# Hybrid decoder block on one core: the 42 expert passes in another order, and two of three parts of the modulation summed by VectorE

## The chip, the cores and the metric

The kernel is one program on one core of a Trainium2 chip, in float32 but for the selection matrices of the expert passes. The metric is the device time of one execution in microseconds (us), lower is better. TensorE (PE) multiplies and transposes, VectorE (DVE) and ScalarE (ACT) work on its results, GpSimd (POOL) works on tables and issues the indirect transfers, SyncE (SP) issues most of the loads from device memory.

## The reference

```python
ada = silu(c) @ w_ada + b_ada                 # 1024 -> 6 x 1024
shift1, scale1, gate1, shift2, scale2, gate2 = split(ada, 6)
u = modulate(h, norm1_g, shift1, scale1)      # rms_norm(h) * g * (1 + scale) + shift
proj = u @ w_in                               # S5 input | q | k | v | indexer q, k, weights | gate_ssm | gate_attn
y_ssm = s5_mixer(...)                         # complex diagonal scan, GELU, GLU
y_attn = dsa_attention(...)                   # top 128 of the keys before each query, ALiBi
mixed = sigmoid(g_ssm) * (y_ssm @ w_proj_ssm) + sigmoid(g_attn) * (y_attn @ w_proj_attn)
h = h + gate1 * (mixed @ w_out)
u2 = modulate(h, norm2_g, shift2, scale2)
h = h + gate2 * moe_ffn(u2, ...)              # 64 experts of width 256, 8 per token, and a shared one
return rms_norm(h, norm_f_g)
```

512 tokens of 1024 numbers. A token goes to 8 of 64 experts, so the experts hold 4096 rows in all. On the reference's own inputs the experts hold, from the fullest down, 152, 150, 137, 133, 124, 111, 110, 106, 103, 100, 99, 96, 95, 95, 89 ... rows; the 30th holds 61, the 31st 60, the 57th 28, the last 12.

## The kernel before

**Modulation.** `w_ada` is loaded in twelve pieces A0 to A11 of 2 MB, four for each of three parts of 2048 columns: part 0 is shift1 and scale1, part 1 gate1 and shift2, part 2 scale2 and gate2. `ada_piece(n)` is eight matmuls of 512 columns on 32 columns of the array each (four of them side by side), with silu(c) spread over 32 columns as the weights; the sum of a part stays in bank `ps[5]`. `ada_row(part)` on VectorE adds the bias and leaves a row of 2048 numbers in four pieces of 512. `rows_of_part(part)` on SP stores parts 1 and 2 to device memory and loads them back spread over all partitions.

**Stream of weights.** All weights but the experts' go through three slots of 2 MB (`strm`), in the order of `stream_items()`, and SP's `load(g)` waits until the item that was in the slot before is used up. SP issues in program order, so an item that waits holds up those behind it.

**Order on TensorE.** It runs one program in a fixed order: the projection to the S5 input, the indexer's projection, then four quarters q of the S5 mixer (`s5_apply`) with the indexer's scores between them, q's projection, attention in the order of `steps_of_attention()` with projections of the gates as fillings, the GLU, the mixing (`branches`, `gates`), the output projection, the router. Pieces A4 to A11 stand between these: A4 before `s5_apply(0)`, A5 and A6 at the head of `s5_apply(1)` and `s5_apply(2)`, A7 after q's projection, A8 to A11 among the steps of attention ("A" steps). In `s5_apply(q)` the output y(q) needs: the rotated scan of VectorE, tables of GpSimd (`s5_tables`, which for quarter q + 1 start when y(q - 1) is copied out), and a Toeplitz block that ACT puts together by eight small transfers inside the core's memory (L993). Groups of matmuls go round five banks, and a group begins when the fifth before it has been taken out.

**Mixing.** For each d of eight, TensorE makes pa(d) and ps(d) (four matmuls each), VectorE multiplies both with the gates and adds them into `mixT`. Between d = 3 and d = 4 stand the four gate groups ga(4) to ga(7), eight matmuls each.

**Expert stage.** The router's counts sort the experts by the rows that they hold; rank 0 is the fullest. A pass works on 128 rows: gather of the rows by an indirect transfer from GpSimd (one pass ahead), transposes, gate and up products, SiLU, transposes, down product, scaling, indirect store by GpSimd. An expert's weights are three loads of 1 MB (gate, up, down). Five slots hold them; load n + 5 takes the slot of load n, its gate and up when the last pass that uses load n has made its gate and up product (`refill_gate_up`), its down after that pass's down product, which TensorE makes during the next pass (`refill_down`). `ORDER_OF_PASSES` is a string, a letter for each kind:

- F: one expert, 128 rows.
- H: a heavy expert, one pass of 128 rows, then a second pass in which its rest shares the 128 rows with another expert.
- Q: 96 rows of one expert, 32 of another.
- T: two passes, 96 rows each, and one light expert that gives 32 rows to both.
- D: two light experts, 64 rows each.

The first eight passes also hold a piece of the shared expert (`shared_down`). An expert with more rows than its passes hold gets further blocks of its own behind the last pass. Once the last pass is done, the rows of all experts are loaded back and summed for each token.

## Time and profile before

| | |
|---|---|
| time, median of three runs (lowest, highest) | 1194.95 us (1187.71, 1195.45) |
| the profiled execution's own time | 1196.4 us |
| its span, first to last instruction | 1194.7 us |
| mean granted clock of TensorE | 0.974 of full speed |
| PE / DVE / ACT / POOL busy | 94% / 44% / 15% / 20% of the span |
| moved by transfers | 323.45 MB, mean 271 GB/s |

Each column of the slices of the page is a fortieth of the span, some 30 us; a digit is the busy share in tenths. A row of a timeline gives start, duration, engine, line, operation, output and inputs, how many, and in brackets the idle time before it and what ended it. A row of the chain gives start, duration and what the chain ran through; a count there holds matmuls and weight loads. "SPq", "ACTq" and "POOLq" are the issuing of transfers.

### The profile page before, as it was taken

How to read it: one execution, taken by the hardware profiler on the slowest of the kernel's cores; microseconds unless marked ns; L12 is line 12 of the kernel's file. 1: busy time of each engine (PE TensorE's matmuls, PEld its weight loads, DVE VectorE, ACT ScalarE, POOL GpSimd, SP SyncE). 2: the span in 40 equal slices, each digit the busy share in tenths (PEclk: the TensorE clock that was granted, in tenths of full speed). 3: DMA queues.
4: the chain of work that ended last, by engine and by line, in shares of the span. 5: the costliest groups of instructions: out<-in, count | busy, mean ns of one | idle time of the engine just before them, and what ended most of it. 6: DMA issues, size and time to landing. Idle time of an engine off the chain costs nothing.

```text
span 1194.7 us, 14782 instructions
## 1 busy us (share of the span) xinstructions
PE 1121.6 (94%) x5570; PEld 493.7 (41%) x5571; DVE 528.6 (44%) x1143; ACT 180.4 (15%) x385; POOL 235.1 (20%) x256
## 2 busy tenths in 40 slices
PE   3899899989999999999799999999999999997997
PEld 1344555433333444445333434444443444333333
DVE  0386776986933202446343433333232332332237
ACT  6212322231213000121000000000000000000001
POOL 6857383100000000020012111112111111111100
PEclk9899888999999999999899999999999999998999
DMA  9860440451331422026999989999999999999887
GB/s 340 209 220 15 166 132 19 159 200 47 141 136 42 174 88 71 36 80 251 417 406 412 399 337 419 419 412 419 419 420 415 401 421 399 413 401 398 319 348 307
DMA packets 87336, 323.45 MB, mean 271 GB/s; under 512 B 29448, under 2 KB 32520, under 8 KB 57568
## 3 DMA queue, kind: packets, MB, share of 16 engines
q1 hardware_dynamic: 67376, 282.93, 60.0%
q0 software_dynamic: 13488, 36.23, 7.8%
q10 hardware_dynamic: 6400, 3.33, 1.1%
q8 instruction: 45, 0.74, 0.2%
q14 instruction: 27, 0.22, 0.1%
HBM read 305.53 MB, written 28.33 MB: 279 GB/s over the span
## 4 chain that ended last, share of the span: by engine, by line
PE 67%; DMA 22%; DVE 7%; issue 2%; ACT 1%; SPq 1%; ACTq 0%; DVEq 0%; POOLq 0%
PE ps L1692 19%; PE ps L2076 11%; DMA ring<-in_w_exp_up 6%; PE ps L2043 6%; PE ps L2105 6%; DMA XT<-u_rows,idx 6%; PE ps L1665 5%; PE ps L1951 5%; DMA ADA<-in_w_exp_down 3%; PE ps L1812 2%; DMA ring<-in_w_ada 2%; DMA ADA<-in_w_exp_up 2%; PE ps L2087 2%; PE ps L1987 2%; PE ps L1711 2%
## 5 line engine op out<-in xcount | busy, mean ns | idle before, releaser
L2076 PE MATMUL ps<-ring,XT 128*32 128x512 f32 (+1 forms) x1152 | 218.6, 610 | 10.2 <-DMA ADA<-in_w_exp_up 6.4
L1692 PE MATMUL ps<-uTs,ring 128*128 128x512 f32 (+1 forms) x416 | 185.5, 602 | 1.3 <-DVE sm L1300 1.3
L1506 DVE TENSOR_TENSOR uTs<-uTs,ps 128x256 f32<-128x256 f32 x44 | 18.5, 421 | 246.5 <-ACT uTs L1113 246.5
L850 POOL DMA_INDIRECT XT<-u_rows,idx x45 | 46.0, 1021 | 377.8 <-DVE idx L1495 348.7
L1692 PEld LDWEIGHTS ps<-uTs,ring 128*128 128x128 f32 (+1 forms) x416 | 77.9, 191 | 100.7 <-issue 100.2
L1556 DVE SCALAR_TENSOR_TENSOR uTs<-ps,gat,ADA 128x512 f32<-128x512 f32 x88 | 62.0, 746 | 112.5 <-PE ps L2105 77.9
L2105 PE MATMUL ps<-ring,uTs 128*32 128x512 f32 (+1 forms) x576 | 109.1, 596 | 2.7 <-DVE uTs L1510 2.3
L2076 PEld LDWEIGHTS ps<-ring,XT 128*32 128x32 f32 (+1 forms) x1152 | 63.4, 121 | 115.4 <-issue 113.1
L1113 ACT ACTIVATE uTs<-ps 128x256 f32<-128x256 f32 x44 | 16.9, 384 | 491.4 <-PE ps L2076 341.8
L2076 PE MATMUL ps<-ADA,XT 128*32 128x512 f32 (+1 forms) x320 | 86.6, 600 | 0.0
L2043 PE MATMUL ps<-ring,XT 128*128 128x512 f32 x192 | 84.4, 592 | 0.0
L856 POOL DMA_INDIRECT expert_rows<-uTs,adx x44 | 44.6, 1014 | 146.5 <-DVE uTs L1556 143.1
L1665 PEld LDWEIGHTS ps<-ident,XT 128*128 128x128 f32 x400 | 49.3, 188 | 46.4 <-DMA XT<-u_rows,idx 24.5
L1665 PE MATMUL ps<-ident,XT 128*128 128x128 f32 x400 | 57.0, 286 | 9.5 <-DMA XT<-u_rows,idx 7.8
L822 POOL DMA_DIRECT2D u_rows<-XT x4 | 2.5, 624 | 293.3 <-DVE XT L1391 293.3
L1951 PE MATMUL ps<-ring,UB 128*128 128x512 f32 x128 | 55.7, 593 | 0.0
L2043 PEld LDWEIGHTS ps<-ring,XT 128*128 128x128 f32 x192 | 35.7, 191 | 40.2 <-issue 40.2
L698 POOL TENSOR_TENSOR ring<-ring 128x512 f32<-128x512 f32 (+4 forms) x31 | 41.4, 1335 | 46.4 <-ACT UB L1004 25.7
L2105 PEld LDWEIGHTS ps<-ring,uTs 128*32 128x32 f32 (+1 forms) x576 | 29.9, 118 | 44.3 <-issue 42.9
L2087 PE MATMUL ps<-ring,uTs 128*128 128x512 f32 x96 | 44.3, 604 | 0.0
L2105 PE MATMUL ps<-ADA,uTs 128*32 128x512 f32 (+1 forms) x160 | 43.6, 596 | 0.0
L1692 PE MATMUL ps<-XT,ring 128*128 128x512 f32 x96 | 42.9, 594 | 0.6 <-DVE XT L1366 0.6
(359 smaller groups left out, 1385.9 us busy)
## 6 DMA issues: line engine op xcount, KB each, us to landing
ring<-in_w_exp_gate SPq DMA_DIRECT2D x52, 1024.0 KB, 13.9
ring<-in_w_exp_up SPq DMA_DIRECT2D x52, 1024.0 KB, 21.9
ring<-in_w_exp_down SPq DMA_DIRECT2D x52, 1024.0 KB, 22.4
ring<-in_w_ada SPq DMA_DIRECT2D x12, 2048.0 KB, 11.4
ring<-in_w_in SPq DMA_DIRECT2D x7, 2048.0 KB, 9.0
ADA<-in_w_exp_gate SPq DMA_DIRECT2D x12, 1024.0 KB, 14.8
ADA<-in_w_exp_up SPq DMA_DIRECT2D x12, 1024.0 KB, 22.0
ADA<-in_w_exp_down SPq DMA_DIRECT2D x12, 1024.0 KB, 23.5
```

Source lines behind the costliest of these rows:

```text
L698: link(E.tensor_tensor(o, x, y, op))
L850: E.indirect_dma_start(xg[par], None, U2D, bass.IndirectOffsetOnAxis(idx[:, col:col + 1], 0), bounds_check=SEQ - 1, oob_is_err=False).then ...
L856: E.indirect_dma_start(YD, bass.IndirectOffsetOnAxis(adx[:, col:col + 1], 0), y, None, bounds_check=SEQ * EK - 1, oob_is_err=False).then_i ...
L1556: ins = V.scalar_tensor_tensor(ye[par][:, c], ps[6 + n][:, :], gat[:, col:col + 1], GATE2[:, c], ALU.mult, ALU.mult)
L1665: return nc.tensor.transpose(o, i, ident[0:k, 0:k])
L1692: ins = mm(b[0:rows_, 0:cols], l, r, start=(k == 0), stop=(k == len(chunks) - 1))
L1711: ins = mm(ps[5][32 * q:32 * (q + 1), :], col, w[:, k, 512 * q:512 * (q + 1)], start=(j == 0 and k == 0), stop=(j == 3 and k == 1))
L1951: ins = mm(b[:, :], mixT[:, k, P * t:P * (t + 1)], w[n][:, k], start=(k == 0), stop=(k == KD - 1))
L2043: ins = mm(a3(ps[0][:, :], 2), xgT[par][:, k], wgu[r][:, k], start=(k == 0), stop=(k == KD - 1))
L2076: ins = mm(a3(ps[0][c, :], 2), xgT[par][:, k, c], wgu[r][:, k], start=(k == 0), stop=(k == KD - 1))
L2087: ins = mm(ps[6 + n][:, :], hTe[:, k], a3(wdn[r], 2)[:, k, 512 * n:512 * (n + 1)], start=(k == 0), stop=(k == 1))
L2105: ins = mm(ps[6 + n][c, :], hTe[:, k, c], a3(wdn[r], 2)[:, k, 512 * n:512 * (n + 1)], start=(k == 0), stop=(k == 1))
```

## The change

1. The order of passes is another string, with other shares of the ranks: 42 passes where there were 44. Ranks 1 to 3 give 128 rows and then 32 (kind H: the second pass is 96 rows of another expert and 32 of the rest), rank 0 has a new kind B (128, then 64 beside a light expert), seven Q instead of four, eight F instead of ten, eleven D instead of ten, four T instead of six. The rows that ranks can hold become 192, three of 160, eight of 128, eighteen of 96, 27 of 64, seven of 32; before they were four of 192, ten of 128, sixteen of 96, thirty of 64, four of 32.
2. Pieces A4 to A11 leave TensorE and the stream. GpSimd loads parts 1 and 2 in sixteen pieces of 1 MB into four places, two in `H`, two in `work`; VectorE multiplies each with its column of silu(c) and adds it up in `mod_sum`, between the steps of the mixing (one after d = 0, 1, 2, 4 and 5, nine after d = 3, two after d = 6). `modulation_part` sums over the partitions with four matmuls by ones: part 1 behind ga(6), part 2 in the first group of the output projection, before its last matmul. `rows_of_part(1)` moves on SP before the load of the second half of `w_out`, `rows_of_part(2)` behind it; x is read again by GpSimd. VectorE takes the factor of scale2 after the first tile's sums instead of before.
3. A3 is loaded into memory of its own (`apart`), so that it needn't wait for A0's slot; the biases of part 0 are loaded behind the four pieces. The stream's order and slots change with it.
4. The semaphores of the rows that are loaded back are those of the weights' slots; the waits are the same.

```diff
-HEAVY, WIDE, THIN = 4, 30, 4
+HEAVY, WIDE, THIN = 4, 30, 7
+FULL = 12
...
-ORDER_OF_PASSES = "QTDTFHDFTFFQFDFDQHDFFTDFDFHTTHDDDQ"
+ORDER_OF_PASSES = "DDFDFQFQTFDTFDQBDHDHQHQFTFDFQTDQDD"
...
+        elif kind == "B":
+            k = light.pop(0)
+            loads += [0, k]
+            passes += [((0, 0, 0, P),), ((0, P, 0, HALF), (k, 0, HALF, HALF))]
         elif kind == "H":
-            j, k = heavy.pop(0), light.pop(0)
+            j, k = heavy.pop(0), slim.pop(0)
             loads += [j, k]
-            passes += [((j, 0, 0, P),), ((j, P, 0, HALF), (k, 0, HALF, HALF))]
+            passes += [((j, 0, 0, P),), ((k, 0, 0, SLIM), (j, P, SLIM, QUARTER))]
...
-    o = [("A", n) for n in range(4)] + [("ssm", 0), ("misc", 0), ("A", 4), ("qi", 0), ("gs", 0), ("A", 5)]
-    o += [("A", 6), ("q", 0), ("A", 7), ("ga", 0), ("A", 8), ("A", 9), ("gs", 1)]
-    o += [("A", 10), ("A", 11), ("glu", 0), ("pp", 0), ("ga", 1), ("pp", 1)]
-    o += [("out", 0), ("out", 1), ("sh", 0), ("shd", 0)]
+    o = [("A", n) for n in range(4)] + [("ssm", 0), ("misc", 0), ("qi", 0), ("gs", 0), ("q", 0), ("ga", 0), ("glu", 0), ("gs", 1)]
+    o += [("pp", 0), ("pp", 1), ("ga", 1), ("out", 0), ("out", 1), ("sh", 0), ("shd", 0)]
...
+APART = 3
+STREAM_SLOT = [0, 1, 2, APART, 0, 1, 2, 0, 1, 2, 0, 1, 2, 1, 0, 2, 0, 1, 2]
+MOD_HOME = [0, 1, 2, 3, 0, 1, 2, 3, 0, 1, 2, 3, 2, 3, 2, 3]
+MOD_STEPS = {0: 1, 1: 1, 2: 1, 3: 9, 4: 1, 5: 1, 6: 2}
...
+        apart = [ADA[:, 0:2048], XT[:, 2048:4096]]
...
+        part_of_w = [Hw[:, 0:2048], Hw[:, 2048:4096], work[:, 0:2048], work[:, 2048:4096]]
+        mod_sum = XT[:, 2048:4096]
...
+            for n, home in enumerate(MOD_HOME):
+                used = [m for m in range(n) if MOD_HOME[m] == home]
+                if used:
+                    pool.wait_ge(S["mod_sum"], used[-1] + 1)
+                elif home < 2:
+                    pool.wait_ge(S["rotated"], NQ)
+                else:
+                    pool.wait_ge(S["y2_ok"], 4)
+                part, k = 1 + n // KD, n % KD
+                pool.dma_start(part_of_w[home], wada_k[:, k, 2048 * part:2048 * (part + 1)]).then_inc(mod_in[home], 16)
+                if n == 11:
+                    pool.wait_ge(S["mod_sum"], 10)
+                    pool.dma_start(H[:], a["x"][0].rearrange("(t p) d -> p t d", p=P)).then_inc(S["x_again"], 16)
...
+            def modulation_terms(n0, n1):
+
+                for n in range(n0, n1):
+                    part, k, home = 1 + n // KD, n % KD, MOD_HOME[n]
+                    dve.wait_ge(mod_in[home], 16 * MOD_HOME[:n + 1].count(home))
+                    if k == 0:
+                        if part > 1:
+                            ada_row(part - 1)
+                        ins = V.tensor_scalar(mod_sum, part_of_w[home], csil[:, k:k + 1], None, ALU.mult)
+                    else:
+                        ins = V.scalar_tensor_tensor(mod_sum, part_of_w[home], csil[:, k:k + 1], mod_sum, ALU.mult, ALU.add)
+                    signal(ins, "mod_sum", n + 1)
...
+            def modulation_part(part):
+
+                pe.wait_ge(S["ada_row"], part)
+                pe.wait_ge(S["mod_sum"], KD * part)
+                for q in range(4):
+                    ins = mm(ps[5][32 * q:32 * (q + 1), :], ones[:, 0:32], mod_sum[:, 512 * q:512 * (q + 1)], start=True, stop=True)
                 ins.then_inc(S["ada_sum"], 1)
...
-                if 1 <= q < 3:
-                    ada_piece(4 + q)
...
                 for d in range(4):
                     projection_t(name, 4 * half + d, w, P * d)
-
-            ada_piece(4)
+                    if d == 2:
+                        modulation_part(1)
...
             rows_out(early(("out", 0, 0)), 0, 0, 0, KD - 1)
+            modulation_part(2)
             pe.wait_ge(S["mixed"], KD)
```

## Rows read from the trace of the kernel before

**Rows 1.** The page: busy share of the transfers in forty slices.

```profile
DMA  9860440451331422026999989999999999999887
```

**Rows 2.** Timeline of TensorE from 115 to 344 us.

```profile
115.52 1.92 PE L1711 MATMUL ps<-ring,sm 128*32 128x512 f32 x16
...
132.67 0.44 PE L1779 MATMUL ps<-ring 128*64 128x128 f32 x4 [2.43 <-DMA ring<-ADA]
...
142.58 3.41 PE L1711 MATMUL ps<-ring,sm 128*32 128x512 f32 x16
...
168.68 3.64 PE L1711 MATMUL ps<-ring,sm 128*32 128x512 f32 x16
...
240.25 1.92 PE L1711 MATMUL ps<-ring,sm 128*32 128x512 f32 x16
...
264.99 1.13 PE L1898 MATMUL ps<-GB,ones 64*128 64x512 f32 x4 [1.30 <-DVE GB L1306]
...
340.00 3.64 PE L1711 MATMUL ps<-ring,sm 128*32 128x512 f32 x32
343.57 1.13 PE L1894 MATMUL ps<-XT,kT 64*128 64x512 f32 x4
...
384.41 3.70 PE L1692 MATMUL ps<-XT,ring 128*128 128x512 f32 x8 [0.61 <-DVE XT L1366]
...
463.48 41.36 PE L1951 MATMUL ps<-ring,UB 128*128 128x512 f32 x96
```

**Rows 3.** Timeline of SP's issues, 117 and 548 us.

```profile
117.50 0.89 SPq L478 DMA_DIRECT2D ring<-in_w_ada  x2
...
548.19 0.36 SPq L566 DMA_DIRECT2D ring<-in_w_exp_gate  x1
```

**Rows 4.** The chain of waits: at 120 us, then in the expert stage.

```profile
120.87 11.55 DMA ring<-ADA
...
686.69 7.02 PE ps L2076 x32
...
724.26 7.00 PE ps L2076 x64
...
736.21 7.00 PE ps L2076 x64
...
1133.33 7.07 PE ps L2076 x64
```

**Rows 5.** Windows: busy us of each engine, TensorE's clock, DMA share, GB/s.

```profile
280.00:328.00 48.00, 47.33 (x167) 18.27 (x165) 46.30 (x69) 7.89 (x29) 0.00 (x0) 1.00 0.22 88
690.00:700.00 10.00, 10.00 (x48) 4.47 (x46) 3.18 (x10) 0.98 (x2) 1.02 (x1) 1.00 0.59 227
```

**Rows 6.** Timeline of VectorE, 245 and 340 us.

```profile
245.71 0.70 DVE L1298 TENSOR_TENSOR ps<-ps,ring 128x512 f32<-128x512 f32 x1 [1.83 <-PE ps L1865]
...
340.18 1.38 DVE L1306 TENSOR_TENSOR GB<-ps,sm 4x512 f32<-4x512 f32 x2 [2.42 <-PE ps L1665]
```

**Rows 7.** VectorE by line and shape, 380 to 545 us.

```profile
L1390 DVE SCALAR_TENSOR_TENSOR XT<-H,sm,ADA 128x1024 f32<-128x1024 f32 x4 | 5.1, 1284 | 0.1
```

**Rows 8.** Issues by line: KB each, median us from issue to landing.

```profile
ring<-in_w_exp_up SPq DMA_DIRECT2D x52, 1024.0 KB, 21.9
...
ring<-in_w_proj_attn SPq DMA_DIRECT2D x2, 1024.0 KB, 9.6
...
u_rows<-XT POOLq DMA_DIRECT2D x4, 512.0 KB, 3.1
```

**Rows 9.** Queue of SP's loads in 690:760, 760:860, 960:1060, 1060:1133: packets, MB, share.

```profile
q1 hardware_dynamic: 3000, 21.89, 75.9%
...
q1 hardware_dynamic: 4868, 35.46, 85.3%
...
q1 hardware_dynamic: 4803, 35.00, 84.7%
...
q1 hardware_dynamic: 3158, 22.97, 78.4%
```

More of the change, by code:

```diff
@@ L1700, in ada_piece @@
             def ada_piece(n):
[L1702 to L1703 removed]
+                j = n
+                slot = arrived(pe, ("A", n))
+                w = [slot[:, 2048 * k:2048 * (k + 1)] for k in range(2)] if slot is not None else apart
                 if n == 0:
                     pe.wait_ge(S["c_silu"], 1)
[L1706 to L1707 removed]
                 for k in range(2):
```

95 lines of the change are left out of this document (52 added, 43 removed).

## The prediction

> **What bounds the kernel now.** First the page's slices of the transfers: little is moved up to slice 18 (some 545 us), and from there on the digit is 9, with 8, 8 and 7 in the last three [rows 1]. So there are two halves. In the first TensorE sets the time; its timeline shows the eight pieces A4 to A11 as groups of their own, and the waits next to them tell what a piece is worth [rows 2]. The second half I read from SP's first weight load, 548.19 [rows 3], and the chain of waits, where gate and up products of a pass follow each other at 724.26 and 736.21, 12.0 us apart, and the last one starts at 1133.33 [rows 4]. SP's loads there say whether weights or passes set the pace: 35.46 and 35.00 MB in 100 us in the two even stretches, but 21.89 in the 70 us from pass 8 on and 22.97 in 73 us near the end, where the even rate, 0.352 MB/us, would have brought 24.7 and 25.7 [rows 9]. The weights are the bound except where SP finds no free slot: from 690 to 700 the DMA share is 0.59 [rows 5].
>
> The profiled execution took 1196.4 us, 1.7 more than its span and 1.45 more than the median of the three runs; I sum against it and take off 1.45 at the end. 12 us, 1%, is about what a measurement of this kernel can tell from no change.
>
> **A4 leaves.** TensorE spends 1.92 us on it and later waits 2.43 at 132.67 for the Toeplitz block [rows 2]. The last transfer of that block was issued at 120.87 and took 11.55 us [rows 4]; SP had put A5 and A6, 4 MB, on the engines at 117.50 [rows 3]. Afterwards one 2 MB item stands there. The wait and the piece, 4.35, are the most that goes, nothing the least. I take 4.3, since half the bytes are ahead of the block and it was late by 2.43 of 11.55.
>
> **A5, A6.** 3.41 and 3.64 us where the piece of A4's form took 1.92 [rows 2]: they run at the lower clock level. What stands behind them takes that level over, and VectorE's rotated scan and GpSimd's tables for the next quarter are then next. Between 0 and 3.4, 3.6; I take half, 1.7 and 2.0.
>
> **A7 to A11.** A7 (1.92): VectorE waits 1.83 for TensorE at 245.71 [rows 6], so it passes on: 1.9. A8: TensorE waits 1.30 for VectorE at 264.99 anyway [rows 2]; 0. A9: from 280 to 328 VectorE is busy 46.30 of 48 [rows 5]; 0. A10 and A11 are 3.64 together at 340.00, and the next product starts at 343.57 [rows 2]; VectorE's spread of the same step runs from 340.18 to 341.56 [rows 6] and binds next: I take 2.9, between 2.0 and 3.6. Also `ada_row(1)`, 0.7 as an addition of 128x512 [rows 6], leaves VectorE between these: within the 1.9.
>
> Sum of the pieces 12.8, bounds 4 to 16. **modulation_part** puts back four matmuls twice: half a piece each, 1.92 / 2 = 0.96, so 1.9. Net 10.9, bounds 2 to 14.
>
> **The sixteen sums on VectorE.** The trace has no such operation on 128x2048; the same form on 128x1024 takes 1.284 [rows 7], so 2.57 each at the same rate, 41 in all. The fast end would be half of that, the slow end twice. VectorE is little used in the mixing, which starts at 384.41 and ends with the output projection at 463.48 [rows 2], 79 us. The nine sums after d = 3 stand while TensorE does 32 matmuls of ga(4) to ga(7), 4 x 3.70 us [rows 2], and hold up VectorE's d = 4: 9 x 2.6 = 23 against 15. But part 1's last five of its eight stand there and one of part 2 comes only after `modulation_part(1)`, so I counted through: n = 3 to 7 end at some 423, ga(6) at 429, n = 8 to 11 at 441, the last at 464. TensorE needs it for `modulation_part(2)` after seven of the eight matmuls of the first output group, each some 0.9 (3.70 / 4), 463.5 + 6 = 470. Six us of cover: 0. Queued behind VectorE's waits for a piece are the multiplications of the next d, and behind those TensorE's fifth group after; without the cover each us of the sums passes through. At twice the price the count ends 14 us later, of which 6 are covered: + 8 as the bound.
>
> **The sixteen loads by GpSimd** of 1 MB each. None like them is in the trace. Nearest rows: GpSimd's store of 512 KB lands in 3.1 us, SP's two 1 MB loads of w_proj_attn in 9.6, and the expert loads in 21.9 with the engines full [rows 8]. I take some 6: the mixing's share of the DMA engines is low [rows 1], which makes the store the nearest row. Each place of `work` is reloaded once the sum before it is done. Part 2 needs five such links, load and sum, between about 384.4 and 470; (470 - 384.4) / 5 - 2.6 = 14.5 us is what a load may take. Behind these waits on GpSimd stands the second load of x only, needed at about 472.
>
> The Trainium skill, "SBUF — State Buffer", section "Who interferes with whom", says that VectorE in a two-port mode, which tensor_scalar can enter, shuts GpSimd out and so starves the transfers that GpSimd issues, while an operation with two inputs from SBUF blocks only GpSimd's reads. By that rule two of the sixteen sums (n = 0 and 8) could hold a load for their own 2.6 us or less; no row here shows it, and it lies within the 14.5. The sum is the same with and without it.
>
> **Moved on SP.** `rows_of_part(1)` now stores and loads ahead of the second half of `w_out`, when `ada_row(1)` is done at 431; that load, held until then, lands by about 449 and is needed at 464. `rows_of_part(2)` waits for about 472 and holds `sh` and `shd`, needed some 50 us later. The biases and x are asked for tens of us before they are used. VectorE's factor of scale2 after the first tile's sums is the same operation moved: 0. If a queue holds `w_out`, TensorE stands at 464; priced with the rival below.
>
> **A3 apart.** The first four pieces come one behind the other with the engines at 9 in the first slice [rows 1]: asking earlier for A3 moves no more bytes: 0, bounds -2 to +1. The renamed semaphores wait for the same things: 0.
>
> **The passes.** A load n + 5 waits for load n to be used up. Before, passes 6 and 7 (F, then H's first half) free the slots for pass 8's loads late; the share fell to 0.59 after 690 [rows 5]. The same at the H of pass 38, in the last stretch [rows 9]. I counted the loads freed after each pass in the new string, starting 2, 4, 5, 7, 8, 10, 11, 13, 14, 16, 17 ...: those allowed stay at least half an expert ahead of what the even rate brings, everywhere. Then weights run without a gap: 64 x 3 x 1.049 = 201.3 MB, / 0.352 = 572 us from the first load, 548.2 + 572 = 1120, where the last gate and up product now starts at 1133.3: 13 less. The lapses sum to the same size: 24.7 - 21.9 + 25.7 - 23.0 = 5.5 MB, / 0.352 = 15.6. TensorE alone could be there earlier: pass 8 starts at 686.7 [rows 4], and 33 passes of 12.0 later is 1083. So two passes fewer gain nothing by themselves, and TensorE will wait for weights in the last ones. Behind the last pass the tail is as now. The reference's rows fit the new shares (192 for 152, 160 for 150 at most, 128 for 124 at most, then 96 for 95, 64 for 61, 32 for 28), so there are no further blocks. Bounds: 0, if new lapses replace the old ones, to 20.
>
> Sum: 1196.4 - 10.9 - 13 = 1172.5, less 1.45 = **1171 us**.
>
> **The rivals.**
> Forecast A: both halves gain as summed, 1171, own range 1164 to 1178.
> B, the expert stage doesn't shorten: same bytes, and a lapse in the new order stands where the counting was too kind, for instance because a store by GpSimd or a gather shares the engines. For it: the transfers stand at 9 in most slices already [rows 1], so that little seems left to win. Against: the two poor stretches [rows 9]. 1195 - 10.9 = 1184.
> C, the first half hardly shortens: what is next late (scan, tables, VectorE's steps of attention) binds under each piece, 3 net. For it: 46.30 of 48 [rows 5]. Against: A4's transfer and the 1.83 of VectorE waiting for TensorE [rows 6]. 1195 - 3 - 13 = 1179.
> D, both in full: 14 and 18, 1163.
> E, slower, one mechanism: loads issued by GpSimd land as late as the expert loads, 21.9 us [rows 8], because they share the engines with SP's stream. From 14.5 us on each us costs five, 5 x 7.4 = 37, and TensorE stands ahead of `modulation_part(2)`: 1171 + 37 = 1208. The gain is used up at 14.5 + 24 / 5 = 19.3, and 1% slower is reached at about 22. Against it: the transfers' share in the mixing.
> F, the change doesn't do what it says: the passes are weights-bound anyway, so that fewer passes bring nothing by their number. This is in A already; its own time is B's.
>
> **How the numbers follow.** A 0.53, B 0.15, C 0.16, D 0.09, E 0.07. The range from 1161 to 1188 takes in A, C, D and B with 4 us of the 8 that the sums may cost; E stays out, with the tails of B and D. Faster by over 1% is under 1183: all of A and D, most of C (0.15), none to a little of B: 0.77. Within 1%: B's bulk, some of C and E: 0.16. Slower: 0.07.
>
> **What would show it.** y(0) without its wait for the Toeplitz block; VectorE's operation of 245.71 some 10 us earlier; SP's first weight load at about 537; the stretch around pass 8 at the even rate; 572 us from that load to the last gate and up product, where it is 585 now; the last sum done before `modulation_part(2)`, with GpSimd's loads landing in under 14.5 us. The prediction is wrong if TensorE stands before `modulation_part(2)`, if the slots lapse elsewhere, or if the clock falls in places where a piece kept TensorE at work.

## The result and the profile after

The changed kernel takes **1187.3 us** (median of 18 runs, 1184.7 to 1190.2) where the kernel before took 1195.1 beside it: ratio 0.9936, 95% interval 0.9926 to 0.9946, 7.7 us less. I had forecast 24 less. The gain is real and under the 1% mark; the forecast's mechanisms mostly appeared, but most of what they were worth did not. That 1187 lies in the stated range, 1161 to 1188, is luck: both halves came short together, which no rival had.

The profiled execution took 1187.85 us (span 1186.1). Against the profiled 1196.4 of before that is 8.5 less: 2.1 before SP's first weight load, 6.0 between that load and the last gate and up product, 0.4 behind it.

First the page of the kernel after, its line of busy transfers in forty slices, beside [rows 1].

```profile
DMA  9751300320113784325999999999999999999887
```

The last three slices are as poor as before. Then TensorE's timeline, to be laid beside [rows 2] (start, duration, line, operation, and in brackets what it waited for).

```profile
40.27 30.16 PE L1871 MATMUL ps<-ring,uTs 128*128 128x512 f32 x64 [4.58 <-DMA ring<-in_w_in]
...
130.13 0.44 PE L1838 MATMUL ps<-ring 128*64 128x128 f32 x4
...
140.06 3.67 PE L1817 MATMUL ps<-ring 128*128 128x64 f32 x16
143.66 1.98 PE L1823 MATMUL ps<-ring 128*64 128x64 f32 x32
145.57 8.12 PE L1746 MATMUL ps<-uTs,ring 128*128 128x512 f32 x16
...
262.26 1.13 PE L1957 MATMUL ps<-GB,ones 64*128 64x512 f32 x4 [3.04 <-DVE GB L1342]
...
342.72 2.84 PE L1746 MATMUL ps<-uTs,ring 128*128 128x512 f32 x6
...
424.73 1.06 PE L1773 MATMUL ps<-XT,ones 128*32 128x512 f32 x8
...
460.17 6.17 PE L2008 MATMUL ps<-ring,UB 128*128 128x512 f32 x14
466.27 1.07 PE L1773 MATMUL ps<-XT,ones 128*32 128x512 f32 x8
...
786.67 8.35 PE L2134 MATMUL ps<-ring,XT 128*32 128x512 f32 x64 [7.66 <-DMA ring<-in_w_exp_up]
...
1089.79 1.07 PE L2134 MATMUL ps<-ring,XT 128*32 128x512 f32 x3 [6.53 <-DMA ADA<-in_w_exp_up]
...
1125.13 7.09 PE L2134 MATMUL ps<-ring,XT 128*64 128x512 f32 x32 [3.23 <-DMA ring<-in_w_exp_up]
```

To read it: y(0), at 130.13, has no wait for the Toeplitz block any more (2.43 before). But what now follows the indexer's scores directly, at 140.06, takes 3.67 and 1.98 where those two groups took 2.00 and 1.15 behind piece A5 before, and the next 8.12 instead of 7.13. `modulation_part` takes 1.06 and 1.07. In the second half, TensorE waits for weights.

The times at which the same step starts give a ledger; each line's own gain is the difference to the line above, and it holds all that lies between the two steps.

| step that starts | before | after | ahead | own gain | forecast |
|---|---|---|---|---|---|
| end of first projection | 68.25 | 70.26 | -2.0 | A3 apart: -2.0 | 0 |
| y(0) | 132.67 | 130.13 | 2.5 | A4: 4.5 | 4.3 |
| y(1) | 158.72 | 156.34 | 2.4 | A5: -0.1 | 1.7 |
| y(2) | 185.36 | 183.11 | 2.3 | A6: -0.1 | 2.0 |
| VectorE at L1334 | 245.71 | 242.99 | 2.7 | A7: 0.5 | 1.9 |
| product with GB | 264.99 | 262.26 | 2.7 | A8: 0 | 0 |
| product behind it | 270.12 | 268.45 | 1.7 | behind A8's place: -1.0 | 0 |
| product behind A9 | 306.27 | 304.60 | 1.7 | A9: 0 | 0 |
| product behind A10, A11 | 347.21 | 342.72 | 4.5 | A10, A11: 2.8 | 2.9 |
| output projection | 463.48 | 460.17 | 3.3 | modulation_part(1): -1.2 | -0.95 |
| SP's first weight load | 548.19 | 546.06 | 2.1 | modulation_part(2): -1.2 | -0.95 |

The ledger is of one execution each. Over all traces, those of the experiments below included, the first weight load is issued at 546.7 to 550.7 (mean 547.9) in the six with the old modulation, and at 543.5 to 546.6 (mean 545.3) in the ten with the new one and A3 apart, so that 2.1 is typical, but single lines can be off by a us or more.

The loss of 1.0 stands behind the place that A8 left. TensorE now waits 3.04 there, at 262.26, where it waited 1.30, and its granted clock falls behind that wait. The windows (busy us of the engines, clock, DMA share, GB/s) of before, then of after:

```profile
262.00:268.00 6.00, 4.54 (x24) 1.37 (x16) 5.73 (x12) 0.28 (x1) 0.00 (x0) 1.00 0.70 239
...
262.00:268.00 6.00, 5.74 (x20) 2.44 (x20) 5.07 (x9) 2.44 (x12) 0.00 (x0) 0.72 0.01 3
```

VectorE's timeline holds the operation of [rows 6] and the last of the new sums.

```profile
242.99 0.70 DVE L1334 TENSOR_TENSOR ps<-ps,ring 128x512 f32<-128x512 f32 x1 [2.65 <-PE ps L1924]
...
391.96 2.35 DVE L1414 SCALAR_TENSOR_TENSOR XT<-H,sm,XT 128x2048 f32<-128x2048 f32 x1
...
455.03 4.82 DVE L1414 SCALAR_TENSOR_TENSOR XT<-ring,sm,XT 128x2048 f32<-128x2048 f32 x2
```

A sum takes 2.35 (estimate 2.57 from [rows 7]); the last ends at 459.85, 6.4 us before TensorE reaches `modulation_part(2)` at 466.27 without a wait. The issues by line (KB each, median us to landing) show GpSimd's loads at 7.2 and 7.3 (taken 6, allowed 14.5), and the up weights slower than the 21.9 of [rows 8].

```profile
ring<-in_w_exp_up SPq DMA_DIRECT2D x52, 1024.0 KB, 26.1
...
ring<-in_w_ada POOLq DMA_DIRECT2D x10, 1024.0 KB, 7.3
...
H<-in_w_ada POOLq DMA_DIRECT2D x6, 1024.0 KB, 7.2
```

The Trainium skill, "SBUF — State Buffer", section "Who interferes with whom", would let VectorE's two tensor_scalar sums hold such a load up; they took 1.29 and 1.28 us, and with loads landing in 7.2 to 7.3 no row here shows it.

In the expert stage, SP's queue in 690:760, 760:860, 960:1060 and 1060:1133 (packets, MB, share), against [rows 9]:

```profile
q1 hardware_dynamic: 3320, 24.18, 82.6%
...
q1 hardware_dynamic: 4810, 35.02, 85.1%
...
q1 hardware_dynamic: 4746, 34.54, 83.9%
...
q1 hardware_dynamic: 3258, 23.75, 81.0%
```

The first gap is filled (21.89 before, and the share in 690:700 is 1.01 instead of 0.59), the even stretches are poorer, and the end is hardly better. Counted from each kernel's own first load, the change is ahead by 3.41 MB after 200 us (71.49 against 68.08), 9.7 us at 0.352 MB/us, and loses 1.48 MB of it in the next 300 (104.19 against 105.67), 4.2 us. From first load (546.06) to last gate and up product (1125.13) it needs 579.1 us; before 585.1; forecast 572. The chain of waits in the last stretch shows that product behind a transfer (start, us, what), where [rows 4] had products behind each other:

```profile
1042.88 9.94 PE ps L2134 x64
...
1065.77 23.88 DMA ADA<-in_w_exp_up
1089.79 8.68 PE ps L2134 x64
...
1104.98 20.02 DMA ring<-in_w_exp_up
1125.13 7.09 PE ps L2134 x32
```

TensorE's waits for gate and up weights from 560 to 1130 (us in total, times, longest us), of before and then of after:

```profile
PE ps L2076 <- DMA ADA<-in_w_exp_up: 6.4, 1, 6.4
PE ps L2076 <- DMA ring<-in_w_exp_up: 3.1, 2, 1.9
...
PE ps L2134 <- DMA ring<-in_w_exp_up: 14.2, 3, 7.7
PE ps L2134 <- DMA ADA<-in_w_exp_up: 13.2, 3, 6.5
```

They are 9.5 us before and 27.4 after. So before, TensorE's own passes set the pace for most of the stage; in the gap at pass 8 it was busy 10.00 of 10 us [rows 5], and no product waited there. With two passes fewer, the weights set the pace.

### The profile page after: what moved, and what is told of

Its sections match the earlier page's. It is cut to its first block, busy times and chain, and to the rows that moved or that the text cites. A ratio compares the mean times of both kernels' runs of the same rounds, so it can differ in the third digit from the quotient of the medians.

```text
span 1186.1 us, 14631 instructions
## 1 busy us (share of the span) xinstructions
PE 1095.0 (92%) x5494; PEld 484.2 (41%) x5495; DVE 556.7 (47%) x1136; ACT 178.8 (15%) x381; POOL 241.0 (20%) x271
## 4 chain that ended last, share of the span: by engine, by line
PE 69%; DMA 21%; DVE 6%; ACT 2%; issue 1%; SPq 1%; DVEq 0%; POOLq 0%
PE ps L1746 20%; PE ps L2134 15%; DMA ring<-in_w_exp_up 7%; PE ps L2163 5%; DMA ADA<-in_w_exp_up 5%; PE ps L2008 5%; PE ps L1719 4%; PE ps L2101 4%; DMA XT<-u_rows,idx 4%; PE ps L1871 3%; PE ps L2145 2%; PE ps L2045 2%; DMA ring<-in_w_in 2%; DMA ring<-expert_rows 1%; PE ps L2191 1%
## 5 line engine op out<-in xcount | busy, mean ns | idle before, releaser
L2134 PE MATMUL ps<-ring,XT 128*32 128x512 f32 (+1 forms) x1264 | 222.7, 617 | 24.1 <-DMA ADA<-in_w_exp_up 13.2
L1746 PE MATMUL ps<-uTs,ring 128*128 128x512 f32 (+1 forms) x416 | 188.8, 610 | 1.3 <-DVE sm L1336 1.3
L1610 DVE SCALAR_TENSOR_TENSOR uTs<-ps,gat,ADA 128x512 f32<-128x512 f32 x84 | 59.2, 746 | 107.6 <-PE ps L2163 78.2
L2134 PE MATMUL ps<-ADA,XT 128*32 128x512 f32 (+1 forms) x272 | 98.0, 632 | 3.3 <-DMA ring<-in_w_exp_up 3.3
L2101 PE MATMUL ps<-ring,XT 128*128 128x512 f32 x160 | 70.3, 592 | 0.0
L1719 PE MATMUL ps<-ident,XT 128*128 128x128 f32 x384 | 53.8, 283 | 7.0 <-DMA XT<-u_rows,idx 5.4
L2163 PE MATMUL ps<-ADA,uTs 128*32 128x512 f32 (+1 forms) x136 | 47.2, 596 | 0.0
L851 POOL DMA_DIRECT2D ring<-in_w_ada x10 | 5.3, 528 | 197.7 <-DVE XT L1402 161.9
L2101 PEld LDWEIGHTS ps<-ring,XT 128*128 128x128 f32 x160 | 29.7, 191 | 33.5 <-issue 33.5
L2145 PE MATMUL ps<-ring,uTs 128*128 128x512 f32 x80 | 36.9, 604 | 0.0
## 6 DMA issues: line engine op xcount, KB each, us to landing
ring<-in_w_exp_up SPq DMA_DIRECT2D x52, 1024.0 KB, 26.1
ring<-in_w_exp_down SPq DMA_DIRECT2D x52, 1024.0 KB, 25.7
ADA<-in_w_exp_gate SPq DMA_DIRECT2D x12, 1024.0 KB, 14.5
```

The source lines that it names most:

```text
L1610: ins = V.scalar_tensor_tensor(ye[par][:, c], ps[6 + n][:, :], gat[:, col:col + 1], GATE2[:, c], ALU.mult, ALU.mult)
L1719: return nc.tensor.transpose(o, i, ident[0:k, 0:k])
L1746: ins = mm(b[0:rows_, 0:cols], l, r, start=(k == 0), stop=(k == len(chunks) - 1))
L2101: ins = mm(a3(ps[0][:, :], 2), xgT[par][:, k], wgu[r][:, k], start=(k == 0), stop=(k == KD - 1))
L2134: ins = mm(a3(ps[0][c, :], 2), xgT[par][:, k, c], wgu[r][:, k], start=(k == 0), stop=(k == KD - 1))
L2145: ins = mm(ps[6 + n][:, :], hTe[:, k], a3(wdn[r], 2)[:, k, 512 * n:512 * (n + 1)], start=(k == 0), stop=(k == 1))
```

## The experiments

All are made from the kernel after unless it says before. "Stage" is first weight load to last gate and up product. The kernel before, run beside them, had medians of 1194.1 to 1197.2. A stage is read from one execution; the two of before differ by 1.7 us.

| kernel | us | ratio, 95% interval | stage us |
|---|---|---|---|
| after | 1187.3 | 0.9936 (0.9926-0.9946) | 579.1 |
| new order of passes alone | 1188.9 | 0.9964 (0.9950-0.9978) | 578.4 |
| new modulation alone | 1188.7 | 0.9949 (0.9935-0.9963) | 580.5 |
| before again, one execution | 1193.4 | - | 583.4 |
| filler matmuls | 1186.3 | 0.9926 (0.9909-0.9942) | 578.5 |
| A3 in the stream | 1185.9 | 0.9921 (0.9908-0.9933) | 579.4 |
| down early, passes 37 to 41 | 1188.1 | 0.9945 (0.9930-0.9959) | 582.2 |
| down early, passes 16, 36, 39 | 1186.3 | 0.9933 (0.9920-0.9946) | 578.5 |
| that and A3 in the stream | 1185.6 | 0.9919 (0.9905-0.9933) | 578.7 |
| interleaved places | 1195.8 | 1.0016 (1.0006-1.0025) | 588.0 |
| before, interleaved places | 1207.2 | 1.0105 (1.0089-1.0121) | 594.8 |
| interleaved, A3 in the stream | 1194.6 | 1.0008 (0.9998-1.0019) | 587.8 |
| spread places by a table | 1175.5 | 0.9823 (0.9809-0.9837) | 567.4 |
| the table, rows in order | 1187.0 | 0.9936 (0.9921-0.9951) | 579.4 |
| before, spread places | 1180.0 | 0.9880 (0.9861-0.9899) | 569.7 |
| spread places, A3 in the stream | 1176.1 | 0.9839 (0.9823-0.9856) | 567.5 |
| places by groups | 1172.8 | 0.9812 (0.9795-0.9828) | 565.0 |
| interleaved places by the table | 1194.2 | 0.9995 (0.9985-1.0004) | 585.8 |
| before, places by groups | 1178.6 | 0.9865 (0.9849-0.9881) | 568.4 |

**The two halves apart.** One kernel is before with the new order of passes only, the other after with the old order; the core of the edit is the string:

```
-ORDER_OF_PASSES = "QTDTFHDFTFFQFDFDQHDFFTDFDFHTTHDDDQ"
+ORDER_OF_PASSES = "DDFDFQFQTFDTFDQBDHDHQHQFTFDFQTDQDD"
```

> The kernel before with the new order of 42 passes and nothing else. Theory: the two halves add up, and the order by itself shortens the stretch from the first weight load to the last gate and up product from 585.1 to some 579 us, as it did in the changed kernel (546.06 to 1125.13), because only the gap after pass 8 goes. Then 1195.1 - 6 = 1189 and the first weight load stays at 548. Rival: the stage in the changed kernel suffers from something that the new modulation left behind (later loads, other memory), and the order alone gives the 13 us that were forecast: 1182.

> The changed kernel with the order of 44 passes of before. Theory: only the 2.1 us by which the first weight load came earlier (548.19 to 546.06) are left: 1193, with the expert stage at 585 from first load to last gate and up product and the gap after pass 8 back. Rival: the halves aren't independent, and the sums or loads of the modulation touch the stage: more than 3 us away from 1193.

The order alone takes 6.7 us off the stage of the profiled execution and, by the ratio, 4.3 off the time; its TensorE waits for weights in the same passes as after. The modulation alone gives 6.1 where I expected 2, as its rival had it. Of these, 4.6 are in the stage, although nothing of the stage was edited: its pass 0 begins 25.3 us after the first weight load (28.5 before), and 16.24 MB instead of 15.12 arrive in the 50 us around pass 8. So the gains, 4.3 and 6.1, don't add up to the 7.7 of both. I asked whether the late pass 0 belongs to the kernel before or to one execution:

> The kernel before once more, for its trace alone. With the modulation changed and the old order the last gate and up product came 580.5 us after the first weight load, where it was 585.1 in the trace of before; there the first pass began 28.5 us after that load, in the others 25.1 to 26.5. Theory: that was chance in one execution (the first gather took 10.4 us, and TensorE's clock was low), and a second trace of before shows the first pass within 27 us and the last gate and up product at 580 to 583. Rival: it belongs to the kernel before, and both numbers come back within 1 us.

In the second trace it was 28.2 us: the late pass 0 belongs to the kernel. The stage was 583.4, 1.7 shorter, so the gains of 6.7 and 4.6 are 5.0 and 2.9 against this trace. With the old order TensorE waits 7.5 us for expert weights in the kernel with the new modulation, so there too its passes set the pace for most of the stage, and a pass 0 that begins 3 us sooner shows in the time; with the new order the weights bind, and it doesn't. That reading is argued; why the first gather lands sooner (8.49 us instead of 10.39) is open, the more so as it takes 9.47 with the old modulation and the new order.

**The lower clock.** Eight matmuls into an unused accumulator stand where A4, A5 and A6 were.

```
+            def filler():
+                for k in range(2):
+                    for q in range(4):
+                        mm(ps[5][32*q:32*(q+1), :], csil[:, k:k+1].broadcast_to((P, 32)), uT[:, 4*k+q, :], start=True, stop=True)
...
+                if q < 3:
+                    filler()
```

> The changed kernel with eight matmuls of the form of a piece (on data that is there, their result unused) put back ahead of the first three quarters of the S5 mixer, where A4, A5 and A6 stood; no loads with them. Theory: after the indexer's scores TensorE runs at its lower clock for some us whatever it does, so that without A5 and A6 the matmuls behind them ran slowly instead (16 of 128x64 in 3.67 us where they took 2.00, then 32 in 1.98 where 1.15, 16 of 128x512 in 8.12 where 7.13). Then the filler of A4 costs 1.9 and those of A5 and A6 within 0.5 each: y(2) is 1.9 to 2.9 later than in the changed kernel, the time 1189 to 1190. Rival: each filler costs its own length, 1.9 to 3.6: y(2) 7 to 9 later, the time 1194 to 1196.

Nothing is lost in the time, 1186.3, where I expected 1189 to 1190. In the trace the first projection ends at 68.76 (70.26 in after). From there y(0) takes 61.92 us instead of 59.87, so the filler in A4's place does cost its own length. From y(0) on, y(1) takes 25.45 instead of 26.21, and y(2) then 26.35 instead of 26.77: the other two cost nothing. TensorE's timeline of this kernel has the second filler first:

```profile
140.61 2.79 PE L1772 MATMUL ps<-uTs,sm 128*32 128x512 f32 x16
143.34 2.00 PE L1825 MATMUL ps<-ring 128*128 128x64 f32 x16
145.26 1.15 PE L1831 MATMUL ps<-ring 128*64 128x64 f32 x32
146.35 7.13 PE L1746 MATMUL ps<-uTs,ring 128*128 128x512 f32 x16
```

With it the groups behind are back at 2.00, 1.15 and 7.13; without it they take 3.67, 1.98 and 8.12, 3.5 us more than with it, against the filler's 2.79. The granted clock in 140:145 is 0.50, the level of 1.2 GHz, in before and after alike:

```profile
140.00:145.00 5.00, 5.00 (x26) 2.45 (x30) 3.69 (x8) 2.77 (x7) 4.79 (x3) 0.50 0.04 5
...
140.00:145.00 5.00, 5.00 (x42) 4.82 (x42) 3.93 (x4) 1.16 (x3) 4.84 (x3) 0.50 0.13 22
```

What stands behind the scores pays for it here, so work removed there is worth nothing. I had seen this and taken half.

**A3 back in the stream.**

```
-STREAM_SLOT = [0, 1, 2, APART, 0, 1, 2, 0, 1, 2, ...
+STREAM_SLOT = [2, 0, 1, 2, 0, 1, 2, 0, 1, 2, ...
...
-            for n in range(4):
+            for n in range(2):
...
-            for g in list(ITEMS)[4:]:
+            for g in list(ITEMS)[2:]:
```

> The changed kernel with A3 back in the slot of A0 and the biases of part 0 issued behind A1, as before. Theory: A3 in memory of its own is what made the start later (first projection at 40.27 where it was 39.01, its end 70.26 where it was 68.25): the first projection is back at 39.0, its end at 68.2, and the time falls by 2, to 1185.3. Rival: the pieces, the first projection's weights and the small loads share the engines and the order among them doesn't matter: no change, 1187.3.

The projection starts at 39.12 as expected (40.27 after; 39.01 before) but then needs 30.81 instead of 30.16. The time falls by 1.4 to 1.8, with intervals that overlap; in the other three pairs of kernels below it falls by 0.7 and 1.2 and rises by 0.6. Over all traces the first projection ends at 67.83 to 70.26 (mean 69.4) in the ten with A3 apart and at 67.69 to 70.12 (mean 68.6) in the ten with it in the stream. So memory of its own costs about 1 us, not clear of noise, and the 2.0 of the ledger is in good part one execution's.

**The end of the stage.** The down product of the pass before, and its loads, go ahead of a pass's gate and up products.

```
+EARLY_DOWN = 37
...
-                if p + 1 == NP:
+                if p >= EARLY_DOWN:
```

> The changed kernel, with the down product of the pass before ahead of gate and up in the last five passes (37 to 41), and SP's loads of down weights ahead of those of gate and up there. Theory: the gap of transfers that is left near the end (a share of 0.44 from 1100 to 1106) comes from a circle: TensorE waits for gate and up weights, the down product behind it waits with it, its slot stays taken, and SP, which issues in order, waits for that slot with the next gate and up load behind. With the circle cut the last gate and up product starts 4 to 8 us earlier, some 1119, and the time is 1180 to 1183. Rival: the transfers are at their rate there and the weights can't come sooner: within 1 us of 1187.3.

> The changed kernel with the down product of the pass before ahead of gate and up in passes 16, 36 and 39 alone (and in the last one, as before), where TensorE waited 7.7, 6.0 and 6.5 us for weights, and SP's loads in the matching order. With the down product early in all of the last five passes the waits for weights were gone, but each pass took some 16 us, since TensorE then waited for the chain through SiLU and VectorE instead. Theory: in the three passes that wait anyway the early down product is free, its slots come free 6 to 16 us sooner, and the last gate and up product comes 4 to 6 us earlier: 1181 to 1184. Rival: the loop of weights, slots and passes is bound on both sides and only its stalls move: within 1.5 us of 1187.3.

> Both: A3 in the stream again and the down product early in passes 16, 36 and 39. If each does what its theory says, the first projection starts at 39.0 and the tail is 4 to 6 us shorter: 1180 to 1183. If the tail doesn't move, it is at the time with A3 in the stream alone, 1186.

The first of these takes all waits for weights out of the last passes and gains nothing (the share of the engines from 1100 to 1106 in after, 0.44 in its expectation, is 0.66, with TensorE busy all the time): passes are then 14.9 to 16.6 us apart (1062.70, 1079.19, 1094.12, 1110.75, 1127.18), because VectorE's and ScalarE's work between gate/up and down is no longer covered. In the second (passes 16, 36 and 39) the chain of waits ends so:

```profile
1102.55 8.40 DMA XT<-u_rows,idx
...
1112.72 5.30 PE ps L2167 x32
...
1119.99 3.65 PE ps L2167 x16
1123.65 6.88 PE ps L2138 x32
```

A gather has taken the place of the weights there, and in pass 16 TensorE waits 11.07 us for down weights instead of 7.66 for up weights; the stage is the same within 1 us. Adding A3 gives A3's gain alone. Neither order settles the loss; it went as the rivals had it.

**The sixteen parts of a load.** Each load counts its semaphore up by sixteen, one per part. From the trace's records of these counts for the down weights (they share theirs with no other load), the time from the first to the last part, mean us by 50 us from 550 on, by when a load ends (in the trace's own clock, some 11 us ahead of the times in the profile):

```
                     550  600  650  700  750  800  850  900  950 1000 1050 1100
before               1.8  4.2  5.8  3.3  7.6 11.1 15.9 19.7 19.3 21.0 17.8 14.2
before again         1.9  5.3  8.0  4.1  8.4 11.4 16.2 20.6 20.7 22.5 15.7 10.4
modulation alone     2.1  6.7 12.6  4.3  8.0 11.7 15.9 18.5 20.6 19.5 15.5  9.2
order alone          2.2  7.1 11.9 14.0 18.1 20.0 16.2 17.0 18.2 20.1 20.7 14.4
after                2.8  8.8 12.7 14.3 19.5 20.5 16.4 16.9 19.7 20.1 20.7 14.4
down early, 16 ...   2.5  7.8 12.4 14.3 19.8 16.6  6.4  6.8  9.6 13.0 17.4 13.8
after, in order*     3.0  9.3 14.9 16.9 21.4 19.5 14.9 15.6 18.3 20.4 21.5 14.4
after, spread        2.4  5.9  8.1 11.4 14.1 16.1 16.2 16.3 16.3 17.5 18.6 12.1
after, by groups     1.9  4.7  7.1  8.8 10.1 12.0 13.4 15.7 16.7 17.4 17.3 11.4
after, interleaved*  2.4  7.9 12.4 14.8 19.3 21.4 18.3 18.7 18.4 21.2 22.7 17.0
before, spread       1.4  3.6  4.7  2.3  3.0  5.7  8.1  8.7 12.0 11.3 10.2  7.2
before, by groups    1.3  2.5  3.6  2.5  3.0  4.3  5.8  6.7  9.6  9.4  9.0  5.8
(* by the table of places)
```

The parts drift apart by 20 us, and a matmul waits for the last one. With the old order of passes, and so with the gap, the spread falls around 700 (5.8 to 3.3, 8.0 to 4.1, 12.6 to 4.3); with the new order, which has no gap there, it rises. So in a gap the late parts catch up. A small spread alone is not yet a gain: with the down product early in pass 16 it is 6.4 to 9.6 from 850 to 1000, behind a gap of its own (TensorE waits 11.07 us there, and the share in 810:820 is 0.83), and the time is that of after. The rows that GpSimd gathers and stores could be the load that makes some parts late: an expert's rows fill its places from the first partition on, so first partitions have more of them. The first try put row s in place 8 * (s mod n/8) + s div (n/8), in after, in before, and with A3 in the stream:

```
-    ins = V.tensor_tensor(hot_p[:, :, r0:r0+n], bc(iota[:, s0:s0+n], TT, 1), posm..., ALU.is_equal)
+    to = hot_p[:, :, r0:r0+n].rearrange("p t (e i) -> p t i e", i=8)
+    ins = V.tensor_tensor(to, slot, place, ALU.is_equal)
```

> The changed kernel with the rows of an expert laid out otherwise within their places of a pass: with n places, row s goes to partition 8 * (s mod n/8) + s div (n/8) of them, where it was partition s. Nothing else moves. The traces show that the sixteen parts of one load of 1 MB end apart: 1 us at the start of the stage, 24 us from first to last by 784 and some 20 from there on (in the trace of before 3 to 8 us up to 790 and then as much). Theory: an expert's rows fill the first partitions of their places and the missing ones the last, so that of the gathers and stores the partitions 0 to 7 carry 336 rows in all, the partitions 120 to 127 only 80, the mean is 256; if each transfer engine has eight neighbouring partitions, the slowest has 80 rows x 8 KB = 0.66 MB more than the mean, 25 us at the 0.026 MB/us of one engine, and every load waits for its part. Spread out, the parts end within a few us, and the last gate and up product comes 10 to 20 us earlier: 1167 to 1177. Rival: the parts end apart for another reason (engines are dealt out in another way, or row packets cost all alike): within 1.5 us of 1187.3, with the parts as far apart as before.

> The same layout in the kernel before: partitions 0 to 7 carry 349 rows there, the last eight 91. Theory: the slowest part has 93 rows x 8 KB less, some 29 us, of which TensorE's 44 passes let 10 to 20 through: 1175 to 1185. If so, the new order of passes is worth about what its two passes fewer free on TensorE. Rival: 1195.

> The rows laid out so, and A3 in the stream again. The two don't touch: 1 to 2 us under the changed kernel with the rows laid out so.

All three are 8 to 12 us slower than without it, and don't answer the question, since VectorE's comparisons took three times as long (lines by shape, mean ns):

```profile
L1532 DVE TENSOR_TENSOR uTs<-iota,UB 128x384 bf16<-128x384 f32 x18 | 33.7, 1871 | 0.1
```

against, in the kernel after,

```profile
L1535 DVE TENSOR_TENSOR uTs<-iota,UB 128x384 bf16<-128x384 f32 x18 | 9.9, 550 | 0.1
```

So the next kernels compare with a table that GpSimd writes once; row s = a*n/8 + b gets place 8b + (a+b) mod 8, or, in the control, place s.

```
+    E.iota(to[:, 8*b+i0:8*b+i1], [[n//8, i1-i0]], base=(i0-b) % 8 * (n//8) + b, ...)
...
-    ... bc(iota[:, s0:s0+n], TT, 1) ...
+    ... bc(iota[:, s0:s0+n] if s0 else place_of[n], TT, 1) ...
```

> The changed kernel with the rows of an expert spread over its places by a table that GpSimd writes once, so that VectorE's comparisons keep their form (with the layout before they had taken 1.9 to 2.5 us instead of 0.55 to 0.68 and held up the passes). Row s of n goes to place 8b + (a + b) mod 8 with a, b the quotient and the rest of s by n/8; the few units that begin behind their expert's first row stay as they were. Both by eight neighbouring partitions and by partition mod 16 the heaviest of sixteen classes then carries 27 to 35 rows more than the mean, where it was 80 by neighbours. Theory: the rows' places decide how far the sixteen parts of a load end apart, as the halved growth up to 750 in the layout before suggests; the spread falls under 10 us and the time by 5 to 15, to 1172 to 1182. Rival: it has another reason; the parts stay 15 to 20 us apart and the time is within 2 us of 1187.3.

> The control to the spread rows: the same table, the same instructions and the same reads of it, but its numbers are 0 to n - 1 in order, so that every row lies where it lay in the changed kernel. Theory (the places of the rows): no gain, the time of the changed kernel, 1186 to 1189, and the parts of a load 15 to 20 us apart. Rival (the table's memory, timing or GpSimd's 75 instructions did it): 1175.

> The kernel before with its rows spread by the same table. Theory: in the gap at pass 8 the slow parts caught up (the parts were 3 us apart behind it, and 14 in the changed kernel at the same time), so that the gap was no lost time for the part that sets the end, and closing it alone won little. With the rows spread the stage of before has even parts but still its gaps, some 15 us of them: last gate and up product 574 to 580 us after the first load, 1183 to 1190, so that the change is worth 9 to 15 us on spread rows where it was worth 7.7. Rival: gaps and parts have nothing to do with each other, and the change is worth the same 7 to 8: 1183 at most and the stage at 573 or less.

> The changed kernel with its rows spread and A3 in the stream again. The first projection starts 1 us sooner: 1173.5 to 1175.5.

Spread places take 12 us off the kernel after (1175.5); the same table with rows in order takes nothing off (1187.0). So it is the places, shown. With them SP's loads bring more in the even stretches, 760:860 and 960:1060 (35.02 and 34.54 MB in after):

```profile
q1 hardware_dynamic: 4959, 36.11, 86.5%
...
q1 hardware_dynamic: 4915, 35.79, 85.8%
```

All transfers together move 420 and 419 GB/s there, against 411 and 401 in after. Before gains 15, more than I expected; its time and stage came as the rival there had them. By this a second belief falls: the change is worth 4.5 us on spread rows by the medians, 6.8 by the ratios, not 9 to 15. Its windows still show the gap at pass 8 (busy us of the engines, clock, share, GB/s):

```profile
680.00:690.00 10.00, 10.00 (x42) 3.75 (x40) 3.81 (x6) 0.00 (x0) 1.63 (x2) 1.00 0.76 305
690.00:700.00 10.00, 10.00 (x46) 4.53 (x46) 4.04 (x12) 0.98 (x2) 2.02 (x2) 1.00 0.80 304
```

yet its stage is 569.7, below the 572 I had given for a stage without gaps: in this kernel the gap is not lost time. The reason stands in the list of TensorE's waits from 560 to 1130, which has no expert weights at all; its longest entry is for the gathers of rows:

```profile
PE ps L1675 <- DMA XT<-u_rows,idx: 7.5, 6, 3.5
```

Once the rows are spread, the 44 passes of TensorE are the bound of before, and no weight that lands sooner helps. The kernel after with spread places still waits 20.6 us for weights. A3 in the stream adds nothing here.

But the parts still drift to 16 to 18 us with spread places. Three more runs ask which partitions go with one part. Counted from the routing of this input in the kernel's passes, the sets {4k to 4k+3 and 32+4k to 35+4k}, k = 0 to 7, and the same 64 higher, have at most 76 rows more than their mean of 256 in after with the rows in order, 31 with spread places, 77 interleaved by the table. The fourth layout fills them in turn: 14. (The expectations have 80, 78 and 13; 80 is the number of before.)

```
+STEP = {P: 16, SLIM: 24, HALF: 8, QUARTER: 8}
+FIRST = {P: (8, 72, 0, 64), SLIM: (7, 23, 15), HALF: (0, 32), QUARTER: (0,)}
...
+    E.iota(to[:, 32*x:32*(x+1)], [[-1 if first % 8 else 1, 8], [STEP[n], 4]], base=first, ...)
```

> The table of places again (as in the run with spread places, 1175.5, stage 567.4 us), now so that the sixteen groups {4k to 4k+3, 32+4k to 35+4k} of partitions, and the same 64 higher, get their rows in turn. Counted from this input's routing in the kernel's passes, the heaviest such group has 13 rows more than the mean of 256; it had 80 more with the rows in order and 31 more with spread places. Theory G, the sixteen parts go with these groups: going from 80 to 31 took 12 us off the stage, 0.245 us a row, so 18 rows less take off another 4: stage 563, 1171 us, and the spread of the parts falls below the 16 to 18 us of that run, to under 10. Rival, the parts go with eight neighbouring partitions, or with the partition's number modulo 16: these groups are no better filled than with spread places, so 1175 to 1178, spread 16 us or more. The Trainium skill (DMA: Bandwidth & Descriptors, section The descriptor swizzle) states the groups of theory G for a load to 128 partitions.

> The interleaved places (row s in place 8 * (s mod n/8) + s div (n/8)), which cost 1195.8 with VectorE's slow comparisons, now through the table, so that the comparisons are those of the kernel after. Counted as in the run with places by group, the heaviest group of theory G has 78 rows more than the mean, as with the rows in order (80); the heaviest eight neighbouring partitions are well filled. Theory G: nothing gained, stage 577 to 581, 1185 to 1189 us, spread of the parts about 20 us as in the kernel after. Rival, eight neighbouring partitions: like spread places or better, 1172 to 1177, stage 564 to 568.

> The kernel before with places by the groups of theory G: heaviest group 5 rows over the mean, 29 with spread places (1180.0, stage 569.7), 80 in order (1195, stage 585.1). Theory G alone, 15.4 us for 51 rows, 0.30 a row: 24 rows take off 7: stage 562.5, 1173 us, and against places by group in the kernel after (1171) the change would be worth about 2. Rival, with even parts the gap at pass 8 is lost time as I forecast: the stage stays near 569, 1179 to 1181, and the change is worth some 8 to 10.

Interleaved places by the table remain 7 us slower than after (1194.2): this speaks against eight neighbouring partitions, which are filled almost as with spread places there, as what a part goes with, and the slow comparisons had been only some 2 of the 8.5 us. Theory G has the sign right; that it got slower, not the same, it doesn't explain (six of its sixteen sets are then over 320 rows, three with the rows in order; argued). Places by groups are the best of all, 1172.8, but by 2.7 us (1.3 by the ratios) with overlapping intervals, not 4, so the time doesn't tell them from spread places; the stage is 565.0, and the drift grows more slowly, as theory G has it, but ends at the same 17 us, not under 10. The chain of waits of this kernel still ends behind a transfer:

```profile
1091.70 19.59 DMA ring<-in_w_exp_up
1111.42 9.90 PE ps L2144 x32
```

And before with places by groups (1178.6, stage 568.4) keeps its gap; its drift is under 10 us throughout, and TensorE waits for no expert weights from 560 to 1130. Theory G had 1173 and 562.5. Stage and time came as the rival had them, but the change is worth 5.8 us here, less than its 8 to 10. With TensorE's passes as the bound, better filled sets had nothing left to win.

## Why the prediction was wrong

**The first half: the step that failed is "What stands behind them takes that level over ... I take half, 1.7 and 2.0".** It was not half: A5 and A6 gave nothing, and the filler shows that their places cost nothing when filled again. A7 gave about a quarter, since TensorE then waits 1.16 us for ScalarE at 241.75. A8, priced 0, cost 1.0 (the granted clock is 0.72 in 262:268, where it was 1.00; that this is the cause is argued), and A9 gave its 0. A3's own memory, priced 0, cost 2.0 in the profiled execution and about 1 over all traces. A4 (4.5 for 4.3) and A10 and A11 (2.8 for 2.9) came as summed: there a wait for a transfer, and a clock at the upper level, stood beside the piece. `modulation_part` was 2.4 for 1.9. Together 2.1 instead of 10.9; rival C's 3 was nearer, and its mechanism half right: the clock, not the next engine, took the most.

**What was hidden was hidden.** The sixteen sums, GpSimd's loads, the stores and loads moved on SP, and x loaded again: TensorE waits at neither `modulation_part`. Rival E (loads landing at 21.9) is false: 7.3.

**The expert stage: the step that failed is "Then weights run without a gap: 64 x 3 x 1.049 = 201.3 MB, / 0.352 = 572 us", with the premise "The weights are the bound except where SP finds no free slot".** The counting of slots was right at pass 8, where 9.7 us of bytes came back. But the rate of 0.352 MB/us did not stay: after the gap, before ran at 105.67 MB in 300 us and after at 104.19, which takes back 4.2 us. The even rate is no ceiling, since places of the rows, which change neither the bytes nor the passes, raise it to 36.11 and 35.79 MB in 100 us. That the late parts catch up in the gap is what the table of parts shows; that the slowest of sixteen parts sets the rate, and so that the missing gap cost the 4.2 us, is argued. The second gap, near the end (TensorE waiting 6.0, 6.5 and 3.2 us in the last passes), stayed: 23.75 MB where 25.7 were forecast, 22.97 before. Weights, the SiLU chain and the gather are within a few us of each other there, as the down-early kernels show, so mending one uncovers the next.

The premise was too simple as well. In before TensorE was busy all through the gap, and its waits for gate and up weights are 9.5 us in the whole stage, the first at 932.94, 230 us behind the gap. Its own passes and the weights were nearly level as bounds. With the rows placed by groups, before no longer waits for weights, and its stage is 16.7 us shorter, to 568.4 (the waits, the lower clock around them, 0.92 in 1100:1130, and 3 us up to pass 8); there TensorE's passes are the bound. After, with the same places, is bound by the weights, at 565.0. So the change is worth 4 to 6 us on such rows by the medians (1180.0 against 1175.5 and 1176.1; 1178.6 against 1172.8), and 5 to 7 by the ratios.

The Trainium skill, "DMA: Bandwidth & Descriptors", section "The descriptor swizzle", gives the sets of theory G as those that one DMA engine writes in a load to 128 partitions. The two layouts by the table agree with it in sign (no gain for 77, a gain for 14) and not in size; no row here names the engine of a part.

**Open:** what still drives the parts 17 us apart in after when those sets are filled evenly, and only 10 in before; why interleaving costs 7 us; why the first gather lands sooner with the new modulation.

## What to carry to other kernels

Before a gap in a stream of transfers is counted as lost time, look at whether the engine that uses the bytes stood still for them, in the gap and behind it: here TensorE was busy all through it. Then look at how far apart the parts of one load end: if they drift, a gap may be where the late ones catch up, and without it the stream can run slower. Where gathers fill tiles from partition 0, spread the rows over the partitions; it cost a table and brought 12 to 15 of 1190 us here, more than the change under study. And a matmul group that runs at the lower clock level can be worth nothing when it is removed, as here, where what followed it then ran there in its place.

## What the runs showed that I had not expected

- The sixteen parts of 1 MB loads ended 20 us apart, with landings of 26.1 us; with rows in other places, the same bytes came 12 to 15 us sooner, and before no longer waited for weights at all.
- Eight matmuls put in at 140.61 (2.79 us) cost nothing: the three groups behind them fell from 3.67, 1.98 and 8.12 to 2.00, 1.15 and 7.13.
- VectorE's comparison of 128x384 written to places eight apart took 1871 ns, and 550 written in order.
